# Start and end of a hybrid attention and retention block rebuilt: weights in two pieces, last tiles transposed by TensorE, constant products in two waits

### Which function is being tuned?

```python
u = rms_norm(x, pre_norm_gain)                    # x: (16, 4096, 1024) float32
fq, fk, fv, fz, ff, rq, rk, rv, rz = split(u @ w_in)   # 4 x 512, 8, 4 x 512 columns
c = cumsum(log_sigmoid(ff + fox_forget_bias))
# forgetting attention: 8 heads of 64, causal
fox = softmax(fq @ fk.T / 8 + c[t] - c[s]) @ fv
fox = fox * silu(fz)
# retention: 4 heads of 128, chunks of 64, rotary q and k, group norm
ret = group_norm(chunkwise_retention(rotary(rq), rotary(rk) / sqrt(128), rv))
ret = ret * silu(rz)
out = concat(fox, ret) @ w_out
y = x + rms_norm(out, post_norm_gain)
```

### What does the change do?

The weights come in two pieces (retention and forget columns, then the attention columns) in place of four, both issued at the start with a semaphore for each of the eight row blocks, so that VectorE scales and TensorE uses a block as it lands. The first input tile is issued ahead of the constants; the second norm's gain is loaded with the first reload. The first pair's stages that need the second piece are sorted behind all others of its iteration. ORDER is changed for all iterations. The last two mixed tiles are transposed by TensorE and copied by VectorE, the last one into a buffer of its own (uT[0]). TensorE runs 60 matmuls of 512 columns on constants (identity, and one column of the mask) ahead of the first use of each piece; their results are overwritten.

```diff
--- before.py
+++ after.py
@@ -24,13 +24,16 @@
 COLD_X = 4
 COLD_R = 2
+COLD_M = 2
 VS_AHEAD = 2
 COL = {"fq": 0, "fk": 512, "fv": 1024, "fz": 1536, "ff": 2048, "rq": 2056, "rk": 2568, "rv": 3080, "rz": 3592}
-W_PIECE = {"rq": 0, "rk": 0, "rv": 1, "rz": 1, "fq": 2, "fk": 2, "fv": 3, "fz": 3}
-W_COLS = [(2048, 3080), (3080, 4104), (0, 1024), (1024, 2048)]
+W_PIECE = {"rq": 0, "rk": 0, "rv": 0, "rz": 0, "fq": 1, "fk": 1, "fv": 1, "fz": 1}
+W_COLS = [(2048, 4104), (0, 2048)]
 def bcast_ap(ap, dims):
@@ -100,16 +103,16 @@
 ORDER = """
-wscale B 0 / ff B / gn cb / load_cs b / f_add B / rq a 0 / load c / rq a 1 / rot_q a / load_cs a / radd_q a / rot_k a /
-square c / fz ca 0 / fz ca 1 / tanh_f ca / gate_f ca / rk a 0 / rk a 1 / mt e / lf B / fz cb 0 / fz cb 1 / rstd c / radd_k a /
-gate_f cb / rv a 0 / tanh_f cb / wscale B 1 / rt a / rv a 1 / rz a 0 / rz a 1 / rvs a / tanh_r a / xn c / xt c / gate_r a /
-csum B / out0 e 0 / out0 e 1 / osq0 e / og0 e / cumsum B / out1 e 0 / out1 e 1 / osq1 e / og1 e / mt f / load d / sc a / Sd a /
-orstd e / wscale B 2 / fqk0 B 0 / kv a / st a / fqk0 B 1 / fqk0_out B / ro a / oret a / stb a / post e / rq b 0 / rq b 1 /
-out0 f 0 / out0 f 1 / rot_q b / radd_q b / store e / rk b 0 / rk b 1 / reload f / bn a / gr a / rot_k b / osq0 f / out1 f 0 /
-out1 f 1 / radd_k b / og0 f / rt b / osq1 f / gn a / og1 f / rv b 0 / rv b 1 / rvs b / rz b 0 / post f / rz b 1 / orstd f /
-rstd d / tanh_r b / gate_r b / fqk1 B 0 / square d / fqk1 B 1 / kv b / store f / fqk1_out B / reload e+ / sc b / Sd b / st b /
-fqk2 B 0 / wscale B 3 / fqk2 B 1 / xn d / fqk2_out B / xt d / ro b / oret b / stb b / fqk3 B 0 / fqk3 B 1 / bn b / gr b /
-fv a 0 / fv a 1 / fv_out a / fv b 0 / fv b 1 / fv_out b / fqk3_out B / wohalf B
+wscale B 0 / ff B / gn cb / load_cs b / f_add B / rq a 0 / load c / rq a 1 / rot_q a / load_cs a / square c / radd_q a /
+rot_k a / fz ca 0 / fz ca 1 / tanh_f ca / gate_f ca / rstd c / rk a 0 / rk a 1 / mt e / lf B / fz cb 0 / fz cb 1 / radd_k a /
+gate_f cb / rv a 0 / tanh_f cb / rt a / rv a 1 / rz a 0 / rz a 1 / rvs a / tanh_r a / xn c / xt c / gate_r a / csum B /
+out0 e 0 / out0 e 1 / osq0 e / og0 e / cumsum B / out1 e 0 / out1 e 1 / Sd a / osq1 e / mt f / load d / sc a / orstd e /
+og1 e / wscale B 1 / fqk0 B 0 / fqk0 B 1 / fqk0_out B / ro a / kv a / stb a / post e / oret a / rq b 0 / st a / rq b 1 /
+out0 f 0 / out0 f 1 / rot_q b / radd_q b / store e / bn a / reload f / rk b 0 / rk b 1 / gr a / osq0 f / out1 f 0 / radd_k b /
+out1 f 1 / og0 f / rv b 0 / rot_k b / rv b 1 / rt b / osq1 f / gn a / og1 f / rvs b / post f / orstd f / rz b 0 / rz b 1 /
+tanh_r b / gate_r b / fqk1 B 0 / rstd d / square d / kv b / reload e+ / fqk1 B 1 / store f / fqk1_out B / sc b / Sd b / st b /
+fqk2 B 0 / fqk2 B 1 / fqk2_out B / xn d / ro b / oret b / stb b / fqk3 B 0 / fqk3 B 1 / bn b / gr b / fv a 0 / xt d / fv a 1 /
+fv_out a / fv b 0 / fv b 1 / fv_out b / fqk3_out B / wohalf B
 """
@@ -156,10 +159,21 @@
             elif 0 <= tile[who] < 2 * TP:
                 here.append((stage, tile[who], part))
         n = gr.first[C + 1] - gr.first[C] if C is not None else (2 if it == TP + 2 else 0)
+        if it == 1:
+            second = ("fqk0", "fqk1", "fqk2", "fqk3", "fqk0_out", "fqk1_out", "fqk2_out", "fqk3_out", "fv", "fv_out", "wohalf")
+            late = [x for x in here if x[0] in second or (x[0] == "wscale" and x[2] == 1)]
+            here = [x for x in here if x not in late] + late
         total = sum(COST.get(x[0], 0.0) for x in here)
         early = min(n, 2)
         rest = n - early
         spent, given = 0.0, 0
+        if it == TP + 2:
+            here = [x for x in here if x[0] == "mt"] + [x for x in here if x[0] != "mt"]
+            while early > 0:
+                att_step(None)
+                early -= 1
         for entry in here:
             cost = COST.get(entry[0], 0.0)
             if cost > 0.0 and early > 0:
@@ -230,7 +244,7 @@
     cold = {}
     for stage, g, part in plan:
-        if (stage == "xt" and g < COLD_X) or (stage == "rt" and g < COLD_R):
+        if (stage == "xt" and g < COLD_X) or (stage == "rt" and g < COLD_R) or (stage == "mt" and g >= NG - COLD_M):
             cold[stage, g] = len(cold)
     es = ExitStack()
@@ -298,7 +312,8 @@
         pO = ps("pO", [128, 512], F32)
         const_in = sem("const_in")
-        w_in = [sem(f"w_in{k}") for k in range(4)]
+        w_in = [[sem(f"w_in{k}_{kc}") for kc in range(8)] for k in range(2)]
+        g2_in = sem("g2_in")
         w_out_sem = sem("w_out_in")
         x_in = sem("x_in")
         cs_in = [sem(f"cs_in{k}") for k in range(2)]
@@ -309,7 +324,7 @@
         mt_in = sem("mt_in")
         cold_full = sem("cold_full")
         cold_taken = sem("cold_taken")
-        w_ready = [sem(f"w_ready{k}") for k in range(4)]
+        w_ready = [sem(f"w_ready{k}") for k in range(2)]
         wo_ready = sem("wo_ready")
         pool_init = sem("pool_init")
         pj_full = [sem(f"pj_full{k}") for k in range(3)]
@@ -365,18 +380,17 @@
         def sp_program(e):
+            e.dma_start(out=xin[:, :], in_=x_d[0:128, :]).then_inc(x_in, 16)
             e.dma_start(out=ident[:, :], in_=ident_d[:, :]).then_inc(const_in, 16)
+            e.dma_start(out=g1t[:, :], in_=g1t_d[:, :]).then_inc(const_in, 16)
+            e.dma_start(out=fbt[:, :], in_=bcast_ap(fb_d, [[0, 128], [1, FOX_HEADS]])).then_inc(const_in, 16)
+            e.dma_start(out=triu[:, :], in_=triu_d[:, :]).then_inc(const_in, 16)
+            e.dma_start(out=rdec[:, :], in_=rdec_d[:, :]).then_inc(const_in, 16)
             e.dma_start(out=maskneg[:, :], in_=mask_d[:, :]).then_inc(const_in, 16)
-            e.dma_start(out=triu[:, :], in_=triu_d[:, :]).then_inc(const_in, 16)
             e.dma_start(out=dT[:, :, :].rearrange("p a b -> p (a b)"), in_=dT_d[:, :]).then_inc(const_in, 16)
-            e.dma_start(out=rdec[:, :], in_=rdec_d[:, :]).then_inc(const_in, 16)
-            e.dma_start(out=g1t[:, :], in_=g1t_d[:, :]).then_inc(const_in, 16)
-            e.dma_start(out=g2t[:, :], in_=bcast_ap(g2_d, [[0, 128], [1, D_MODEL]])).then_inc(const_in, 16)
-            e.dma_start(out=fbt[:, :], in_=bcast_ap(fb_d, [[0, 128], [1, FOX_HEADS]])).then_inc(const_in, 16)
             for stage, g, part in plan:
-                if stage == "load":
-                    if g > 0:
-                        e.wait_ge(xn_done, g)
+                if stage == "load" and g > 0:
+                    e.wait_ge(xn_done, g)
                     e.dma_start(out=xin[:, :], in_=x_d[g * 128:(g + 1) * 128, :]).then_inc(x_in, 16)
                 elif stage == "load_cs":
                     i = g % NT
@@ -384,6 +398,8 @@
                         e.wait_ge(radd_done, 2 * (g - 1))
                     e.dma_start(out=cst[:, g % 2, :], in_=cs_d[i * 128:(i + 1) * 128, :]).then_inc(cs_in[g % 2], 16)
                 elif stage == "reload":
+                    if g == 0:
+                        e.dma_start(out=g2t[:, :], in_=bcast_ap(g2_d, [[0, 128], [1, D_MODEL]])).then_inc(g2_in, 16)
                     if g > 0:
                         e.wait_ge(add_done, g)
                     e.dma_start(out=xres[:, :], in_=x_d[g * 128:(g + 1) * 128, :]).then_inc(xres_in, 16)
@@ -401,7 +417,7 @@
                     if g > 0:
                         wait_full(e, "ro", g - 1)
                     e.dma_start_transpose(out=rqkT[:, :, :], in_=qk[:, :]).then_inc(rt_in, 16)
-                elif stage == "mt":
+                elif stage == "mt" and g < NG - COLD_M:
                     e.wait_ge(mulf_done, 4 * (g // 2 + 1))
                     e.wait_ge(gn_done, g + 1)
                     if g > 0:
@@ -411,7 +427,7 @@
         def pe_program(e):
-            e.wait_ge(const_in, 16 * 8)
+            e.wait_ge(const_in, 16 * 7)
             def claim(stage, g):
                 b, n = ring[stage, g]
@@ -419,13 +435,18 @@
                     e.wait_ge(pj_taken[b], n - 1)
                 return b
+            def fill(bank, n):
+                for _ in range(n):
+                    e.matmul(bank, lhsT=ident[:, :], rhs=bcast_ap(maskneg[:, 0:1], [[128, 128], [0, 4], [1, 128]]), start=True, stop=True)
             def project(stage, g, half):
                 b, n = ring[stage, g]
                 if half == 0:
                     claim(stage, g)
-                    if g < 2:
-                        e.wait_ge(w_ready[W_PIECE[stage]], 1)
                 for kc in range(4 * half, 4 * half + 4):
+                    if g == 0:
+                        e.wait_ge(w_ready[W_PIECE[stage]], kc + 1)
                     m = e.matmul(pj[b][:, :], lhsT=uT[(g // 2) % 2][:, kc, (g % 2) * 128:(g % 2 + 1) * 128],
                                  rhs=W[:, kc, COL[stage]:COL[stage] + 512], start=(kc == 0), stop=(kc == 7))
                 if half == 1:
@@ -438,7 +459,7 @@
                 if k >= 2:
                     e.wait_ge(pt_full, k - 1)
                 if k == 0:
-                    e.wait_ge(cold_taken, len(cold))
```

(50 more changed lines are left out.)

### Where does the old version spend its time?

How to read it: one execution, slowest core, us unless ns; L and a number is a source line. 1 busy time by engine, 2 the same in 40 slices (tenths; PEclk the granted TensorE clock), 3 DMA queues, 4 the chain that set the end, 5 groups by cost and what they waited for, 6 DMA issues and landing times.

```text
span 2163.8 us, 62029 instructions; the slowest of 8 cores (2139.5 to 2163.8 us)
## 1 busy us (share of the span) xinstructions
PE 2015.1 (93%) x21168; PEld 1177.3 (54%) x21168; DVE 990.5 (46%) x2224; ACT 1437.4 (66%) x1888; POOL 1331.7 (62%) x2158
## 2 busy tenths in 40 slices
PE   1499999999999999999999999999999999999976
PEld 0255555555555665565565555555556565655643
DVE  1456555555444443343346665555454444433411
ACT  0023455667778788888884455667677788888884
POOL 4244566666666776667675556666667667766653
PEclk9778899999999999999999999999999999999987
DMA  9933333433332332332234444443333232321102
GB/s 127 115 75 91 91 91 91 92 91 79 67 87 58 82 81 56 58 77 56 53 77 96 96 102 101 92 82 86 84 87 86 58 68 71 83 50 44 50 12 78
DMA packets 240491, 169.05 MB, mean 78 GB/s; under 512 B 201920, under 2 KB 210240, under 8 KB 240192
## 3 DMA queue, kind: packets, MB, share of 16 engines
q1 hardware_dynamic: 234432, 154.59, 31.3%
q0 software_dynamic: 5760, 10.50, 4.7%
HBM read 93.24 MB, written 33.55 MB: 59 GB/s over the span
## 4 chain that ended last, share of the span: by engine, by line
PE 86%; DMA 3%; issue 3%; DVE 3%; ACT 2%; POOL 2%; SPq 0%; DVEq 0%; POOLq 0%; ACTq 0%
PE pj L429 32%; PE pS L447 15%; PE pO L471 13%; PE pj L512 11%; PE pj L560 10%; PE pS L452 2%; DMA W<-w_in 2%; DMA xin<-x 1%; ACT PT L613 1%; POOL VS L866 1%; DVE QT L754 1%; PE pj L543 1%; PE pj L535 1%; PE pj L500 1%; PE pj L544 1%
## 5 line engine op out<-in xcount | busy, mean ns | idle before, releaser
L613 ACT ACTIVATE PT<-pS 128x1024 bf16<-128x1024 f32 (+1 forms) x1088 | 1069.8, 998 | 414.0 <-PE pS L447 322.8
L866 POOL TENSOR_TENSOR VS<-VA,w 128x260 bf16<-128x260 bf16 x1088 | 675.9, 641 | 236.8 <-PE pO L471 127.7
L429 PE MATMUL pj<-W,uT 128*128 128x512 bf16 x3072 | 777.5, 388 | 23.6 <-DVE W L671 15.4
L471 PEld LDWEIGHTS pO<-VS,PT 128*128 128x128 bf16 x8448 | 396.2, 98 | 232.0 <-issue 101.4
L471 PE MATMUL pO<-VS,PT 128*128 128x65 bf16 x8448 | 446.8, 194 | 33.3 <-ACT PT L613 13.4
L429 PEld LDWEIGHTS pj<-W,uT 128*128 128x128 bf16 x3072 | 263.8, 99 | 368.3 <-issue 166.6
L447 PE MATMUL pS<-QT,KT 64*128 64x256 bf16 (+1 forms) x4352 | 422.9, 273 | 0.0
L512 PE MATMUL pj<-uT,W 128*128 128x256 bf16 x2048 | 268.8, 278 | 20.7 <-DVE W L671 10.2
L560 PE MATMUL pj<-WO,mixT 128*128 128x512 bf16 x1024 | 265.0, 390 | 8.5 <-DMA mixT<-mixed 8.5
L512 PEld LDWEIGHTS pj<-uT,W 128*128 128x128 bf16 x2048 | 190.1, 99 | 71.1 <-issue 47.1
L641 DVE TENSOR_TENSOR t_cos<-pj,cst 128x512 f32<-128x512 f32 x128 | 88.2, 689 | 265.5 <-PE pj L429 246.0
(11 more groups left out here) (76 smaller groups left out, 1784.4 us busy)
## 6 DMA issues: line engine op xcount, KB each, us to landing
xin<-x SPq DMA_DIRECT2D x64, 512.0 KB, 5.0
xres<-x SPq DMA_DIRECT2D x64, 512.0 KB, 5.6
y<-o_sb SPq DMA_DIRECT2D x64, 512.0 KB, 3.8
W<-w_in POOLq DMA_DIRECT2D x24, 256.0 KB, 28.5
cst<-cossin SPq DMA_DIRECT2D x64, 64.0 KB, 4.2
W<-w_in POOLq DMA_DIRECT2D x8, 258.0 KB, 16.3
WO<-w_out POOLq DMA_DIRECT2D x8, 256.0 KB, 54.8
mixT<-mixed SPq DMA_TRANSPOSE x64, 3.1
```

Of the source, the lines that this page charges most:

```text
L429: m = e.matmul(pj[b][:, :], lhsT=uT[(g // 2) % 2][:, kc, (g % 2) * 128:(g % 2 + 1) * 128], rhs=W[:, kc, COL[stage]:COL[stage] + 512], star ...
L471: m = e.matmul(pO[:, o:o + 65], lhsT=PT[:, k % N_PT, hh, c0:c0 + 128], rhs=VS[:, k % N_VS, x, hh, :], start=(jj == 0 and x == 0 and r == 0 ...
L613: e.activation(out=PT[:, g % N_PT, :, 0:n], in_=pS[g % 2][:, :, 0:n], func=AF.Exp, scale=0.125).then_inc(pt_full, 1)
L866: e.tensor_tensor(out=VS[:, g % N_VS, :, :, :], in0=VA[:, 2 * jj:2 * jj + 2, 2 * hp:2 * hp + 2, :], in1=bcast_ap(w[:, 2 * jj, 2 * hp:2 * h ...
```

### How fast was the old version?

| | before |
|---|---|
| time, median of 3 runs (lowest to highest) | 2152.82 us (2151.47 to 2153.05) |
| profiled execution, its own time | 2165.35 us |
| its span on the slowest core (core 3; all cores 2139.5 to 2163.8) | 2163.8 us |
| TensorE matmul busy | 2015.1 us, 93% |
| ScalarE, GpSimd, VectorE busy | 1437.4, 1331.7, 990.5 us |
| chain that ended last: TensorE, DMA, VectorE | 86%, 3%, 3% |
| granted clock of cores 0 to 7 | 0.982, 0.981, 0.971, 0.971, 0.987, 0.985, 0.983, 0.983 |

### Did it help?

New time over old: 0.9915, so faster.

| | before | after |
|---|---|---|
| time, median of 4 runs (lowest to highest) | 2152.14 us (2151.21 to 2153.05) | 2134.31 us (2131.13 to 2135.45) |
| ratio, 95% interval | | 0.9915 (0.9898 to 0.9932) |
| profiled execution: start to pair 2, median of 8 cores | 159.6 us | 158.9 us |
| pair 2 to pair 31 | 1798.6 us | 1784.4 us |
| pair 31 to the end | 189.3 us | 183.2 us |

A pair's start is that of its forget product (ff) in the trace.

The account below looks back on a forecast made before the run. It took full DMA at the start and a chain through one output buffer at the end as bounds. Terms 7 - 1 + 2 + 2 = 10 us, later pairs 0, gave 2143 us, range 2131 to 2154.

Parts of the forecast that it names:

- both ends together: Start and end of the kernel: sooner weights 7, fills minus 1, lower clock 2, end 2, summing to 10 us gained.
- the order, put at 0: All later pairs: the new stage order gains 0, give or take 6 us, TensorE being busy 19.94 of 20 us.
- sooner weights: Start: weights begin about 2 us sooner, 4 to 6 us less full DMA; counted as 6 to 8 us, summed as 7.
- the fills: Start: 60 constant products take 16 or 23 us, fit mostly into waits and cost 0 to 3, summed as 1.
- the step that said it would: Start: VectorE still waits for the output weights, so the gain is 6 to 8 us, by which they land sooner.
- The lower clock: Slowest core: if the stretch at granted clock 0.81 only comes sooner, that core gains some us, put at 2.
- The end: Last tiles: transpose idle about 3 becomes about 2, product 6.27 perhaps 5, store chain remains; 2 us gained.
- The strongest other side: Fill delays second piece; 0.81 lasts 60 us longer, costing 11 us; with a worse order 2160; slower overall 0.11.

### Why the prediction had the direction right and the size too small

The forecast was 2143 us, 10 us faster; measured were 2134.3 us, 17.8 faster (ratio 0.9915, 0.9898 to 0.9932). The time lies inside the range, but by luck in the terms: both ends together gave 3 to 5 us instead of 10 (2137.1 to 2134.3 with the new order of stages, 2152.1 to 2146.7 with the old), and the order, put at 0, gave the rest.

**The main cause of the measured gain is the new order of stages in all later pairs.** With the new order alone in the old kernel the time fell to 2137.1 us (ratio 0.9935), 14 to 15 of the 17.8, and with the old order put back in the changed kernel it rose to 2146.7. Between the starts of pairs 2 and 31 a core needs 1798.6 us with the old order and 1784.4 with the new: 12 of these 14 us are idle time of TensorE (36.1 to 23.9 on core 0). Waits to claim one of three PSUM banks that VectorE still has to read fell by 10 us in that stretch (19.2 to 9.3 on core 0). In the old order TensorE claimed the bank of an output projection for kv, a product of the retention, between two halves of another projection, when VectorE was just scaling that output; moving kv and its reader behind two more products alone took 6.0 us off the stretch, 4.5 of them idle time. For the other moves the list of waits speaks, but none was tried by itself.

**The step that failed** is the term "the new order: 0, give or take 6, with TensorE busy 19.94 of 20 us". The new order was worth 14 us in the stretch and 14 to 15 in the time. The window from 280 to 300 us was taken for all; over the whole stretch TensorE was busy 98%, and the missing 2% are 36 us, spread over some 30 pairs in pieces of at most 1.1 us. The list of waits over that stretch names them by line and releaser, and a diff that moves just those lines in just that list should have been priced from it: the four bank waits alone were 19 us.

**The start: forecast 7 us by sooner weights, less 1 for the fills (the 60 constant products ahead of each piece); measured next to nothing.** From the start to pair 2 it took 159.6 us before and 158.9 after, in the median of cores that lie between 154 and 163. Both terms were mis-sized, and they cancel. The weights came sooner by much more than 4 to 6 us: the DMA engines were 0.14 busy from 80 to 100 us instead of full, and VectorE no longer waits for the output weights, against the step that said it would. Without the fills the rebuilt start reached pair 2 at 145.5 us, 14 sooner than before: twice the forecast, and as much as the order brought. What of it is the weights and what the sorting of the first pair's stages was not tried apart. The fills, said to fit "mostly into waits" at a cost of 0 to 3 us, took the gain: the changed kernel without them took 2122.9 us, 11.4 less. Their length was near the lower end of the forecast or under it (16.0 and 13.8 us measured, 16 to 23 forecast); what was wrong is the wait into which they were to fit. Before, TensorE worked 10.9 us of the 20 from 80 to 100 us with the DMA full; with the faster DMA its wait for the second piece lasts only until VectorE has scaled a block, 1.8 us for the first one in the run without fills. Nor can a fill end when the data arrive: it stands in TensorE's order, 60 products long.

**What the fill buys is small.** Behind it the second piece's products run in 10.6 us at a granted clock near 1.00, which is the 2.4 GHz level; without it they take 17.4, at 0.72 in the mean, and the first 5.4 of these go by the pace of VectorE's scaling. So at most 7 us of products are bought with 13.8 us of fill. The Trainium skill, "TensorE: Matmul & The Clock Gate", Part 1 ("What's actually happening"), says that the half clock is the default and that activity releases it; the traces agree, 1.00 behind the fill's 13.8 us of unbroken work and 0.72 without it, where TensorE worked 12.7 of the 20 us from 80 to 100.

**The lower clock: forecast 2 us gained; the runs show none.** The 0.81 up to 265 us was read on core 3, the slowest in the profile before; six of the eight cores, core 0 among them, had 0.96 from 120 to 160 and 1.00 afterwards, and the changed kernel has the same on its core 1. On those six there was no stretch at 0.81 that could come sooner.

**The end: forecast 2 us.** With the rebuilt end taken back the kernel took 2135.5 us, 1.2 more, inside the interval, though the stretch from pair 31 to the end grew by 6 us in the median of the cores (183.2 to 189.0; not at all on core 0, 186.3 and 185.5). The gain is not resolved. The last product but one took 5.08 us instead of 6.27, close to the 5 forecast, and the chain through the single output buffer and the store stayed, as forecast.

**The strongest other side,** a longer stretch at 0.81 through denser work of TensorE and a worse order, did not come: no core of the changed kernel was granted less than 0.96 in the windows from 120 to 340 us, and the fill did delay the second piece, but by what the faster DMA had given.

### What carries over to other kernels?

An engine that is busy 98% of a long steady stretch can still have some of the other 2% to give, here a third of it, and a list of waits by line and releaser over the whole stretch, not a window of 20 us, says what a reordering can take: look at claims of buffers that another engine has yet to read, and put independent work between. Filler work belongs only into a wait that is still there after the change, and should be no longer than it; run the kernel without it. When a change mixes edits at the ends with one that acts in every iteration, price the repeated one first: half a us in each of 29 pairs beat everything done at both ends as they were built, and only without the fills did the start bring as much.

### What did the runs show of the hardware?

The same 10.50 MB of weights, issued by GpSimd, took 4.7% of 16 engines' span before (101.7 us of 2163.8) and 2.9% after (61.8 us of 2132.6), in nearly as many packets (5760 and 5504):

```profile
q0 software_dynamic: 5760, 10.50, 4.7%
```
```profile
q0 software_dynamic: 5504, 10.50, 2.9%
```

The pieces of W are rows of 2048 and 2056 columns instead of 1024 and 1032, all issued early; WO is still issued later, in rows of 1024. What made a packet faster was not isolated.

```profile
117.00:150.00 33.00, 29.42 (x210) 16.01 (x207) 21.14 (x52) 11.57 (x19) 15.06 (x22) 1.00 0.20 44
```
```profile
117.00:150.00 33.00, 31.54 (x186) 16.09 (x184) 19.47 (x49) 10.29 (x17) 13.45 (x20) 0.81 0.19 33
```

The Trainium skill, "TensorE: Matmul & The Clock Gate" (Part 1, "Seeing it yourself"), says that a limiter takes the whole die to 13/16, which is 0.81; the level agrees, but here it held two cores of a die and not the other two, and the measurement decides.
